# Grouped values computed with the weights stationary and turned afterwards; convolution taps placed by the length of jobs

### Which function is being tuned?

```python
h  = modulate(rmsnorm_2(x,  norm1_g[l]), sh1,  sc1)
hc = modulate(rmsnorm_2(xc, norm1_g[l]), csh1, csc1)
a,  naq,  nak,  nav,  gq,  gk,  gv,  gates  = split_in(h  @ w_in[l])    # 1024, 512, 512, 512, 512, 128, 128, 3072 columns
ac, naqc, nakc, navc, gqc, gkc, gvc, gatesc = split_in(hc @ w_in[l])
g_kc, g_vc = rmsnorm_2(heads(gkc, 2), k_norm_g[l]), heads(gvc, 2)

# conv_branch, over 512 channels, CONV_K = 31
u = a[..., :CONV_W] * jax.nn.sigmoid(a[..., CONV_W:])
y = lax.conv_general_dilated(u, conv_w[:, None, :], window_strides=(1,), padding=[(15, 15)], ...,
                             feature_group_count=CONV_W) + conv_b
y = jax.nn.silu(layernorm(y, ln_g, ln_b))

q = axial_rope(rmsnorm_2(heads(gq, 8), q_norm_g[l]), pos_row, pos_col)
k = axial_rope(rmsnorm_2(heads(gk, 2), k_norm_g[l]), pos_row, pos_col)
br_b = na_latent(heads(naq, 8), heads(nak, 8), heads(nav, 8), na_kc, na_vc, na_rpb[l]) @ w_na_out[l]
br_c = gqa_latent(q, k, heads(gv, 2), g_kc, g_vc) @ w_gqa_out[l]        # softmax(q k / 8) v, keys and values of both
x = x + g1 * merge(br_a, br_b, br_c, gates, w_out[l])
```

### What does the change do?

The values of the grouped attention (job 13) were computed with the activations stationary, in four blocks of 128 tokens: 96 products with 128 moving columns, token rows out. They are now computed with the weights stationary, 24 products with 512 moving columns, features out, copied by ScalarE to a scratch tile (`gv_rows`, which shares the place of the last chunk of `a_naq`), and four TensorE transposes after job 14 turn them; a further ScalarE copy brings them to `a_gv`. The taps are split into two halves of the channels. In layer 0 the first half's first tap and taps 1 to 8 are done between the rests of jobs of the convolution's own second input group; the other taps are laid out between the rests of jobs 8 to 23 by new counts (16 for each layer in place of 8 used twice). The rotation of a tile now comes before the rest in its slot, not behind it. Number and size of the tap instructions are the same.

```diff
--- before.py
+++ after.py
@@ -391,6 +391,7 @@
         a_gq = part(13568, 4, S2)
         a_gk = part(15616, S2)
         a_gv = part(16640, 4, P)
+        gv_rows = a_naq[:, 3, :]
         k_sq = part(16128, S2)
 
         s_p = part(17152, 4, S2)
@@ -1064,14 +1065,25 @@
                 ins.then_inc(acc_full[0], 1)
                 job_done()
                 w = job(f"in{l}", 13)
-                for m in range(2):
-                    free(f"gkv{l}", 2 + m, 0)
-                    for e in range(2):
-                        q = 2 * m + e
-                        for k in range(KD):
-                            ins = product(acc[2 + m][:, e * P:(e + 1) * P], h_(k, q * P, (q + 1) * P), w(k), k == 0, k == KD - 1)
-                    ins.then_inc(acc_full[2 + m], 1)
+                free(f"gkv{l}", 2, 0)
+                for k in range(KD):
+                    ins = product(acc[2][:], w(k), h_(k, 0, S2), k == 0, k == KD - 1)
+                ins.then_inc(acc_full[2], 1)
                 job_done()
+
+                def turn_values():
+
+                    pe.wait_ge(acc_free[2], USED[f"gkv{l}"][2] + 1)
+                    free(f"gkv{l}", 3, 0)
+                    for q in range(4):
+                        ins = nc.tensor.transpose(acc[3][:, q * P:(q + 1) * P], gv_rows[:, q * P:(q + 1) * P], ident)
+                    ins.then_inc(acc_full[3], 1)
+
+                def in_naq(m):
+
+                    turn(m)
+                    if m == 0:
+                        turn_values()
 
                 def turn(c):
 
@@ -1107,7 +1119,7 @@
                     if m == 1:
                         head_squares()
 
-                gemm_group(f"naq{l}", f"in{l}", 14 // 4, 0, N=N, between=turn, first_job=14)
+                gemm_group(f"naq{l}", f"in{l}", 14 // 4, 0, N=N, between=in_naq, first_job=14)
                 gemm_group(f"nak{l}", f"in{l}", 18 // 4, 0, N=S2, between=in_nak, first_job=18)
                 pe.wait_ge(head_rooted, l + 1)
 
@@ -1434,11 +1446,12 @@
                 go(k_sq, acc[0][:], ACT.Square)
                 copy(f"gkv{l}", 0, 0, a_gk, acc[0][:], func=ACT.Identity, scale=par("k_g", l))
                 ahead(f"in{l}", 13)
-                for m in range(2):
-                    copy(f"gkv{l}", 2 + m, 0, a_gv[:, 2 * m:2 * m + 2, :].rearrange("p a b -> p (a b)"), acc[2 + m][:, 0:2 * P])
+                copy(f"gkv{l}", 2, 0, gv_rows, acc[2][:])
                 for m in range(4):
                     ahead(f"in{l}", 14 + m)
                     copy(f"naq{l}", m, 0, a_naq[:, m, 0:N], acc[m][:, 0:N], scale=DH ** -0.5)
+                    if m == 0:
+                        copy(f"gkv{l}", 3, 0, a_gv.rearrange("p a b -> p (a b)"), acc[3][:])
                 for m in range(4):
                     ahead(f"in{l}", 18 + m)
                     copy(f"nak{l}", m, 0, a_nak[:, m, :], acc[m][:])
@@ -1995,12 +2008,46 @@
                 V.memset(a_u[:, :, HALO + S:], 0.0)
                 dve.wait_ge(rpb_landed, 16 * (l + 1))
                 V.tensor_tensor(a_rpb, a_rpb, con("na_mask", 0, GRID).unsqueeze(1).broadcast_to([P, 48, GRID]), ALU.add).then_inc(rpb_ready, 1)
+                cy = a_cy.rearrange("p c (s t) -> p c s t", t=S)
+                tapped = [0] * KC
+
+                def conv(c, j):
+                    w = prm[:, bass.ds(j + (PARAM["conv_w"] + (l * KC + c) * CONV_K), 1)]
+                    return V.scalar_tensor_tensor(out=cy[:, c, 0:ns, :], in0=a_u3[:, c, 0:ns, bass.ds(j, S)], scalar=w, in1=cy[:, c, 0:ns, :],
+                                                  op0=ALU.mult, op1=ALU.add)
+
+                def first_taps(half):
+
+                    for c in (2 * half, 2 * half + 1):
+                        V.tensor_scalar(cy[:, c, 0:ns, :], a_u3[:, c, 0:ns, 0:S], par("conv_w", (l * KC + c) * CONV_K), par("conv_b", l * KC + c),
+                                        ALU.mult, ALU.add).then_inc(dve_step, 1)
+                        tapped[c] = step.next()
+
+                def tap(half, j):
+
+                    for c in (2 * half, 2 * half + 1):
+                        dve.wait_ge(dve_step, tapped[c])
+                        conv(c, j).then_inc(dve_step, 1)
+                        tapped[c] = step.next()
+
                 for n in range(2):
                     if n:
                         ahead(f"in{l}", 4 * n)
+                        if l == 0:
+                            for e in range(2):
+                                dve.wait_ge(acc_free[e], USED[f"conv_in{l}"][e] + 1)
+                            first_taps(0)
+                            tap(0, 1)
+                            tap(0, 2)
                     ahead(f"in{l}", 4 * n + 1)
+                    if (l, n) == (0, 1):
+                        tap(0, 3)
+                        tap(0, 4)
                     for e in range(2):
                         ahead(f"in{l}", 4 * n + 2 + e)
+                        if (l, n) == (0, 1):
+                            tap(0, 5 + 2 * e)
+                            tap(0, 6 + 2 * e)
                         full(f"conv_in{l}", e, n)
                         dve.wait_ge(acc_free[2 + e], USED[f"conv_in{l}"][2 + e] + n + 1)
                         V.tensor_tensor(a_u3[:, 2 * n + e, 0:ns, HALO:HALO + S], acc[e][:, 0:N].rearrange("p (s t) -> p s t", t=S),
@@ -2009,23 +2056,13 @@
                         dual_tiles([(k, 1) for k in range(4 * n, 4 * n + 4)], 0, l, slot=4)
                 for e in range(2):
                     dve.wait_ge(acc_free[e], USED[f"conv_in{l}"][e] + 2)
-                cy = a_cy.rearrange("p c (s t) -> p c s t", t=S)
-
-                def conv(c, j):
-                    w = prm[:, bass.ds(j + (PARAM["conv_w"] + (l * KC + c) * CONV_K), 1)]
-                    return V.scalar_tensor_tensor(out=cy[:, c, 0:ns, :], in0=a_u3[:, c, 0:ns, bass.ds(j, S)], scalar=w, in1=cy[:, c, 0:ns, :],
-                                                  op0=ALU.mult, op1=ALU.add)
-
-                for c in range(KC):
-                    V.tensor_scalar(cy[:, c, 0:ns, :], a_u3[:, c, 0:ns, 0:S], par("conv_w", (l * KC + c) * CONV_K), par("conv_b", l * KC + c),
-                                    ALU.mult, ALU.add).then_inc(dve_step, 1)
-                def tap(j):
-                    for c in range(KC):
-                        dve.wait_ge(dve_step, j * KC + (step.base + c - KC + 1))
-                        conv(c, j).then_inc(dve_step, 1)
-
-
-                per_job = [2, 2, 2, 2, 2, 2, 1, 1]
+                for half in range(l == 0, 2):
+                    first_taps(half)
+                begun = 8 if l == 0 else 0
+                order = [(1, j) for j in range(1, begun + 1)] + [(half, j) for j in range(begun + 1, CONV_K - 1) for half in range(2)]
+                per_job = [2, 1, 2, 1, 2, 2, 1, 1, 2, 1, 2, 1, 2, 2, 1, 1] if l == 0 else [1, 1, 1, 1, 3, 3, 1, 1, 0, 0, 2, 2, 2, 3, 3, 4]
+                assert 2 * sum(per_job) + 2 == len(order)
+
                 def rotate(c):
 
                     src = (a_gq[:, c, :] if c < 4 else a_gk)[:, 0:S]
@@ -2036,23 +2073,24 @@
                     V.tensor_tensor(src, src, rs[:, 0:S], ALU.add).then_inc(rotated, 1)
                     dve.wait_ge(rotated, 6 * l + c + 1)
 
-                for i in range(2):
-                    for g in range(8):
-                        ahead(f"in{l}", 8 * i + 8 + g)
-                        if i == 1 and g < 5:
-                            rotate(g)
-                        if (i, g) == (1, 6):
-                            dve.wait_ge(head_rooted, l + 1)
-                            V.reciprocal(head_root[:, 0:8 * (N // P)], head_root[:, 0:8 * (N // P)])
-                            V.reciprocal(head_root[:, 32:40], head_root[:, 32:40]).then_inc(operand_ready, 1)
-                        for t in range(per_job[g]):
-                            tap(i * sum(per_job) + (sum(per_job[:g]) + t + 1))
-                tap(CONV_K - 2)
+                at_tap = 0
+                for g in range(16):
+                    if 8 <= g < 13:
+                        rotate(g - 8)
+                    ahead(f"in{l}", 8 + g)
+                    if g == 14:
+                        dve.wait_ge(head_rooted, l + 1)
+                        V.reciprocal(head_root[:, 0:8 * (N // P)], head_root[:, 0:8 * (N // P)])
+                        V.reciprocal(head_root[:, 32:40], head_root[:, 32:40]).then_inc(operand_ready, 1)
+                    for half, j in order[at_tap:at_tap + 2 * per_job[g]]:
+                        tap(half, j)
+                    at_tap += 2 * per_job[g]
+                for half, j in order[at_tap:]:
+                    tap(half, j)
                 dve.wait_ge(head_spread, l + 1)
                 V.tensor_tensor(a_gk, a_gk, key_factor[:], ALU.mult).then_inc(rotated, 1)
-                step.base += (CONV_K - 1) * KC
-                dve.wait_ge(dve_step, step.base)
                 for c in range(KC):
+                    dve.wait_ge(dve_step, tapped[c])
```

### What does the profiler show before the change?

How to read it: one execution, slowest core, us unless ns; L and a number is a source line. 1 busy time by engine, 2 the same in 40 slices (tenths; PEclk the granted TensorE clock), 3 DMA queues, 4 the chain that set the end, 5 groups by cost and what they waited for, 6 DMA issues and landing times.

```text
span 2091.8 us, 33953 instructions
## 1 busy us (share of the span) xinstructions
PE 1996.3 (95%) x12990; PEld 1758.5 (84%) x12990; DVE 1513.0 (72%) x2770; ACT 883.8 (42%) x1401; POOL 368.9 (18%) x354
## 2 busy tenths in 40 slices
PE   7899999989999999988999999999999998999998
PEld 6789999858999888746888878888888875999998
DVE  7669987696997569876687668575666966675554
ACT  5634444363445432376343332222224347644443
POOL 0003324002335400001100222201231000003223
PEclk9999999989999999899999999999999999999999
DMA  6355565505556422102445325454553310554552
GB/s 257 136 185 201 187 246 202 201 1 185 199 199 213 160 101 81 60 1 73 169 161 185 107 81 196 157 190 181 199 213 142 121 61 21 182 185 162 198 194 88
DMA packets 46990, 318.13 MB, mean 152 GB/s; under 512 B 5008, under 2 KB 8080, under 8 KB 9488
## 3 DMA queue, kind: packets, MB, share of 16 engines
q1 hardware_dynamic: 45568, 309.58, 40.7%
q0 software_dynamic: 1296, 6.82, 0.9%
HBM read 315.33 MB, written 1.05 MB: 151 GB/s over the span
## 4 chain that ended last, share of the span: by engine, by line
PE 83%; DVE 10%; ACT 5%; issue 1%; DMA 0%; POOL 0%; DVEq 0%; ACTq 0%; POOLq 0%
PE ps L663 81%; ACT arena L1184 3%; DVE arena L2016 2%; DVE w_lo L1581 2%; PE ps L912 2%; DVE small L1803 1%; DVE arena L1825 1%; ACT w_hi L1184 1%; DVE ps L1792 1%; DVE arena L1563 0%; ACT L1184 0%; DMA x<-x_in 0%; PE ps L1090 0%; DVE arena L1870 0%; DVE rs L1754 0%
## 5 line engine op out<-in xcount | busy, mean ns | idle before, releaser
L663 PE MATMUL ps<-h_hi,w_hi 128*128 128x256 f32 (+1 forms) x2616 | 831.7, 318 | 23.6 <-DVE h_lo L1573 8.2
L663 PE MATMUL ps<-h_lo,w_hi 128*128 128x256 f32 (+1 forms) x2616 | 823.5, 315 | 0.0
L663 PE MATMUL ps<-h_hi,w_lo 128*128 128x256 f32 (+1 forms) x2616 | 822.9, 315 | 0.0
L1581 DVE TENSOR_TENSOR w_lo<-ring,w_hi 128x1024 fp32r<-128x1024 f32 x457 | 584.2, 1284 | 308.4 <-ACT w_hi L1184 307.7
L1184 ACT ACTIVATE w_hi<-ring 128x1024 fp32r<-128x1024 f32 x457 | 479.2, 1056 | 541.6 <-PE ps L663 497.8
L663 PEld LDWEIGHTS ps<-h_hi,w_hi 128*128 128x128 f32 x2616 | 497.2, 190 | 62.2 <-issue 18.0
L663 PEld LDWEIGHTS ps<-h_hi,w_lo 128*128 128x128 f32 x2616 | 497.3, 190 | 33.4
L663 PEld LDWEIGHTS ps<-h_lo,w_hi 128*128 128x128 f32 x2616 | 497.4, 190 | 33.0
L1184 ACT ACTIVATE arena<-ps 128x512 f32<-128x512 f32 (+2 forms) x246 | 140.2, 576 | 364.1 <-PE ps L663 314.0
L1602 DVE SCALAR_TENSOR_TENSOR ps<-ring,arena 128x512 f32<-128x512 f32 x320 | 223.6, 766 | 0.0
L663 PE MATMUL ps<-hid_hi,w_lo 128*128 128x256 f32 (+1 forms) x736 | 223.0, 303 | 0.0
(11 more groups left out here) (192 smaller groups left out, 2031.3 us busy)
## 6 DMA issues: line engine op xcount, KB each, us to landing
ring<-wstream SPq DMA_DIRECT2D x290, 1024.0 KB, 4.8
arena<-c_in POOLq DMA_DIRECT2D x7, 512.0 KB, 4.6
arena<-rpb POOLq DMA_DIRECT2D x2, 1536.0 KB, 6.7
x<-x_in SPq DMA_DIRECT2D x2, 1024.0 KB, 12.0
out<-arena SPq DMA_DIRECT2D x8, 128.0 KB, 2.0
cst<-consts SPq DMA_DIRECT2D x1, 928.0 KB, 11.9
prm<-params SPq DMA_DIRECT2D x1, 580.0 KB, 10.6
ring<-wstream SPq DMA_DIRECT2D x1, 512.0 KB, 3.5
```

The costliest lines, as they stand in the source:

```text
L663: ins = nc.tensor.matmul(*a, **k)
L1581: V.tensor_tensor(w_lo[:, job % SPLITS, :], raw_job(job), w_hi[:, job % SPLITS, :].bitcast(F32), ALU.subtract).then_inc(weights_ready, 1)
```

### What were the times without the change?

| what | before |
|---|---|
| median of 3 runs | 2092.5 us (2085.4 to 2099.31) |
| profiled execution | 2093.57 us, span 2091.8 us |
| PE busy | 1996.3 us, 95% |
| VectorE (DVE) busy | 1513.0 us, 72% |
| ScalarE (ACT) busy | 883.8 us, 42% |
| granted clock of TensorE over the span | 0.978 |
| L2016 (taps) | 240 instructions, from 762.4 to 1702.0 us |
| L1083 (rope products) | from 801.2 us in layer 0, at 1658.9 and 1666.7 us in layer 1 |

### What happened to the run time?

About level: a run takes 0.37% less time than it did.

The kernel after takes 2090.88 us (median of 20 runs, 2079.02 to 2106.21) against 2098.36 us for the kernel before in 20 runs of its own. The ratio is 0.9963 with a 95% interval of 0.9945 to 0.9982, so 7.8 us less, and at the interval's ends 3.8 and 11.5 us.

What follows compares the result with a forecast made beforehand. TensorE was taken to bound both stages, as long as VectorE keeps up. Gains of 6 us in layer 0, 7 - 4 = 3 us in layer 1 and 2 us of clock gave 11 us: 2081.5 us, 8 in 10 between 2071 and 2092.

Steps and rivals of the forecast that it cites:

- The base: Whole kernel: the starting time of 2092.5 us, from which the forecast took 11 us to reach 2081.5 us.
- The values in 24 wide products: Grouped values, both layers: 5.3 us plus about 0.6 us for transposes replace 10.2 us, 4.3 us less in each layer.
- The waits for rotations: TensorE's waits for VectorE: 1.7 us go in layer 0; in layer 1, 4.6 us, with the values about 7 us won.
- The tail of layer 1: Last three rests of layer 1: six full taps, 9.8 us of VectorE, start scaled key, scores and softmax about 4 us late.
- the clock: Granted clock falls where TensorE stood idle; with that idle time mostly gone, 2 us more are gained.
- The strongest case named for the other side: VectorE limits layer 1, late taps lose 8 us in the tail, early taps delay layer 0's gated products: about 2096 us.

### Why was the prediction right in direction and too large in size?

What was forecast and what came, term by term:

- **The base.** The forecast of 2081.5 us was 11 us off the 2092.5 us that three runs of the kernel before had given. Twenty runs of it gave 2098.36 us. The measured time, 2090.88 us, is 9.4 us above the forecast, and 5.9 us of this, the largest part of the miss, is the base: a median of three runs that lay between 2085.4 and 2099.31 us. The measured gain is 7.8 us (3.8 to 11.5), about 0.7 of the 11 us.
- **The main cause of the measured gain** is TensorE's path in the two stretches that the change touches, one in each layer, from the last gated product of the convolution's input to the first maximum of the softmax. This stage got 7.1 us shorter in layer 0 (114.93 to 107.82 us) and 3.1 us shorter in layer 1 (94.46 to 91.41 us). In layer 0 it takes both parts of the change: with the time at half clock taken out (an estimate from one execution of each kernel), the new form of the values alone brings 1.5 us, the new order of taps and rotations alone 2.1 us, and both 7.1 us. In layer 1 the new order alone measured as much as both (2.9 and 3.1 us); the values alone brought nothing up to the fourth product with the rope matrix (44.1 us behind the stage's start before, 44.3 us with them), and the 2.9 us that they seemed to bring behind it were clock (0.93 before, 1.00 with them, for the same 227 products).
- **The values in 24 wide products** were forecast at 4.3 us a layer. In layer 0 the first product with the rope matrix, which stands behind the values, came 5.3 us earlier and the four transposes took 0.44 us, so 4.9 us. This term was right for TensorE's work, and in layer 0, where VectorE kept up, it came through. A product with 512 columns takes 0.222 us in the stream of the trace. The page "TensorE: Matmul & The Clock Gate" of the Trainium skill (section "Back-to-back issue gap") gives 518 cycles as the gap of an isolated product with 512 columns, that is 0.216 us at 2.4 GHz, which the trace nearly meets; for a stream in which each product has its own weight load the same section gives about 131 ns, and there the measured 222 ns decides.
- **The waits for rotations** in layer 0 were forecast to vanish, and did: TensorE's idle time in the stage fell from 1.75 us to none. The reason holds as well, though the count in it is off: nine half-taps, that is eighteen instructions of about 0.68 us, move ahead, not eighteen half-taps. The forecast also read TensorE as busy in every 10 us but those of one wait in layer 1; in layer 0 it was busy for only 8.45 of the 10 us from 820 us, where these waits lay. That VectorE must be freed for the values to count was right too. With the values alone the waits for rotations grew from 1.7 to 4.8 us in layer 0 and from 4.6 to 7.1 us in layer 1.
- **The tail of layer 1** was forecast to give back 4 of 7 us. Measured from the stage's start, the point where VectorE takes up the weights again after ScalarE's two table loads came 6.7 us earlier (1686.07 - 1620.13 against 1687.42 - 1614.80), and the softmax only 3.1 us earlier: 3.6 us given back. TensorE waits 3.3 us for the scaled key, which VectorE reaches behind five taps. With three of the late taps moved to where VectorE had stood idle for 6.14 us, TensorE's idle time fell from 6.42 to 2.71 us and the stage from 91.41 to 87.63 us, at the same busy time of TensorE.
- **The step that failed is the clock**, a term of 2 us that measured nothing. The forecast said that the granted clock falls where TensorE had stood idle, and added 2 us because that idle time would mostly go. Both halves of this failed. First, the idle time did not go: over the two stages it was 6.45 us before and 6.42 us after, since the late taps put a new wait in the place of the old ones, which the forecast had itself counted as 4 us given back. Second, idle time was not what lowered the clock in layer 0. There the idle time did go to nothing, and the clock still fell to 0.76 in the 10 us that hold a block of two-column products (the sums of squares of the heads); TensorE ran at half clock for about 6.8 us before and as long after. In layer 1 the mean clock went from 0.96 to 0.95, and the mean over whole executions did not rise either (0.980 in 27 of the kernel before, 0.979 in 20 of the kernel after). The same narrow products spread between wide ones kept the clock at 1.00 and took 3.8 us off the stage of layer 0, 3.4 us of it time lost at half clock. So the cause there is the block of narrow products, which the change did not touch. How long the clock stays low behind the block differs between executions (about 3.4 us in three other kernels with the block), and what decides that stays open.

The page "TensorE: Matmul & The Clock Gate" of the Trainium skill (section "Why this matters for your kernels") names idle gaps between bursts of matmuls as what drops the clock. Layer 1 agrees, with a clock of 0.83 in the 10 us of the wait for the rotation, in which TensorE was busy for 6.86 us; in layer 0 the trace shows the drop without such a gap. The two windows, in the kernel after:

```profile
1650.00:1660.00 10.00, 6.86 (x41) 6.42 (x41) 8.82 (x17) 1.83 (x3) 0.00 (x0) 0.83 0.57 211
840.00:850.00 10.00, 10.00 (x56) 8.98 (x55) 6.76 (x11) 1.65 (x2) 0.00 (x0) 0.76 0.00 0
```

Without the clock term the forecast is 9 us, between the 7.8 us of the whole times and the 10.2 us of the two stages. The 2.4 us between these two are inside the interval of the whole time and are not explained further.

The strongest case named for the other side, early taps in layer 0 that hold up the gated products, did not come: from VectorE's first subtraction for the weights of that input group to the last gated product it took 27.94 us before (730.64 to 758.58) and 27.95 us after (746.27 to 774.22).

### What carries over to other kernels?

Where two engines share a path closely, give work off one of them and time off the other together, and price them together: here the shorter products alone turned 3.1 of their some 5 us in layer 0 into waits (idle 1.75 to 4.83 us of TensorE), and the two parts together brought about twice what they bring singly. Before two kernels are compared by one profile each, subtract the time that each lost to the lower clock: here it made two parts that need each other look as if they simply add. When fill work is laid out between deadlines, count it up to the next deadline of another engine (here the scaled key), and put the surplus where the profile shows that the engine stands idle. Before forecasting a clock gain, look at what TensorE executes where the clock falls, not only at its waits: here a block of very narrow products could be spread between wide ones at no cost that the stage shows (104.0 against 104.4 us at full clock).

### What did the runs show of the hardware?

Products with 256 columns in the first block, which no kernel here changed, ran at one of two paces at a full granted clock. Windows of the same 10 us, 600 to 610, first before, then after:

```profile
600.00:610.00 10.00, 10.00 (x91) 10.00 (x90) 8.91 (x15) 4.87 (x6) 3.00 (x4) 1.00 0.56 209
```

```profile
600.00:610.00 10.00, 10.00 (x87) 10.00 (x86) 8.47 (x15) 4.62 (x6) 3.00 (x4) 1.00 0.57 209
```

91 products against 87 in 10 us, about 4% slower, with the weight loads busy all the time in both. In the kernel after it held in both feed-forward stages of the first block, and the gated product that ends the stage's lead-in stood at 774.22 in place of 758.58 us, 15.6 us later, in spite of unchanged work. In the kernel with the narrow products spread, the first of these stages ran at 90 to 91 and the second at 87 to 88, and the same point stood at 766.14 us; the three other experiments had 90 or 91 in both, and the point between 756.63 and 758.03 us. One of these three differs from the kernel after only in where three taps of a later layer stand, so the order of the work does not explain the pace. Each kernel was profiled once, so that the pace changes between executions of one kernel is likely but not shown; what sets it was not tried and stays open. It is larger than the gain of the change, which is why a single pair of spans would have given the wrong sign.

The granted clock has a spread of its own: behind the same 40 instructions of the narrow block TensorE ran at half clock for about 6.8 us in two profiled executions and for about 3.4 us in three.
